# Two delta-rule heads at a time: sample products between the chunk steps, reciprocals in pieces among the level steps, GpSimd masks after VectorE

## What was changed

The products of the samples by their states leave the first chunk step's place and go one head before the second and one head before the third chunk step, into the head's first bank; their turning and their two closing products move with them. The reciprocal of 320 columns becomes four pieces of 80: of the two heads' eight pieces, six are put among the first four level steps and two after the first states; the scaling of both heads follows there. GpSimd makes the level masks' products when both heads' first inverses are done on VectorE, and the low part of the hidden values after the sample masks instead of before. Blank lines are left out.

```diff
@@ GpSimd, gdn_pair
     h = b * 2 + x
     pool.wait_ge(eg_ready, h + 1)
     pool.tensor_tensor(WQ[x][:, 0:NT], qh[x][:, 0:NT], eg[x][:, :], ALU.mult).then_inc(qe_ready, 1)
+if isinstance(b, int) and b == 0:
+    pool.wait_ge(masks_ready, 2)
+pool.wait_ge(l_ready, b * 2 + 2)
+pool.wait_ge(tt_ready, b * 2 + 2)
 for lev in range(5):
     n = 3 if lev < 2 else 2
     for x in range(2):
-        if lev == 0:
-            pool.wait_ge(l_ready, b * 2 + (x + 1))
         pool.tensor_tensor(LV[x][lev].rearrange("p (n t) -> p n t", n=n),
                            LT[x][:, 0:n * P].rearrange("p (n t) -> p n t", n=n),
                            bcast(mlev[lev + 1], n, P), ALU.mult).then_inc(lv_ready, 1)
...
     pool.wait_ge(sv_done, h + 1)
     last = sampled(eg[x][:, SEQ:NT])[:, :, DEC - 1:DEC].to_broadcast([P, NB, P])
     pool.tensor_tensor(sampled(SS[x]), sampled(SS[x]), last, ALU.mult).then_inc(sdec_ready, 1)
-if not (isinstance(b, int) and b == 0):
-    head_lo(b * 2 - 2)
 for x in range(2):
     h = b * 2 + x
...
     pool.tensor_tensor(sampled(VX[x]), bcast(VNs[x], NB, P),
                        mseq.rearrange("p (b t) -> p b t", t=1).to_broadcast([P, NB, P]),
                        ALU.mult).then_inc(vx_ready, 1)
+if not (isinstance(b, int) and b == 0):
+    head_lo(b * 2 - 2)
@@ GpSimd, ahead of the first pair
-pool.wait_ge(masks_ready, 2)
@@ TensorE, gdn_pair
     ins.then_inc(w_done, 1)
     nc.tensor.matmul(T(bb, 0), T(TT[x], 0), T(vp[x], 0), start=True, stop=True).then_inc(u_done, 1)
 for x in range(2):
-    h, bc, bd = b * 2 + x, bank[4 * x + 2], bank[4 * x + 3]
+    bc, bd = bank[4 * x + 2], bank[4 * x + 3]
     pe.wait_ge(vn_ready, b * 8 + (x + 1))
     nc.tensor.matmul(bc[:, 0:P], T(kdec[x], 0), T(VN[x], 0), start=True, stop=True).then_inc(su_done, 1)
     nc.tensor.matmul(bd[:, 0:64], T(VN[x], 0), QT[x][:, 0:64], start=True, stop=True)
+def samples_by_state(x):
+    h, ba = b * 2 + x, bank[4 * x]
     pe.wait_ge(w_ready, h + 1)
     pe.wait_ge(qe_ready, h + 1)
     pe.wait_ge(states_in[x], b * 16 + 16)
     for s_ in range(NB):
         rhs = WQ[x].rearrange("p (n t) -> p n t", n=2)[:, :, SEQ + s_ * DEC:SEQ + (s_ + 1) * DEC]
-        dst = bd[:, SEQ:TW].rearrange("p (n t) -> p n t", n=2)[:, :, s_ * DEC:(s_ + 1) * DEC]
+        dst = ba[:, 0:P].rearrange("p (n t) -> p n t", n=2)[:, :, s_ * DEC:(s_ + 1) * DEC]
         nc.tensor.matmul(dst, SS[x][:, s_ * P:(s_ + 1) * P], rhs, start=s_ == 0, stop=False)
-    nc.tensor.matmul(bd[:, NT:TW], T(vp[x], 2), TT[x][:, SEQ:NT], start=False, stop=True)\
+    nc.tensor.matmul(ba[:, 64:P], T(vp[x], 2), TT[x][:, SEQ:NT], start=False, stop=True)\
         .then_inc(sv_done, 1)
+def turn_samples(x):
+    nc.tensor.transpose(bank[4 * x][0:64, P:2 * P], vsT[x][:, 64:128], ident[:, :]).then_inc(vs_turned, 1)
 for c in range(1, CHUNKS):
     t0, lo = c // 2, c * CHUNK
+    if c == 2:
+        pe.wait_ge(vs_ready, b * 2 + 1)
+    if c < 3:
+        samples_by_state(c - 1)
+    if c == 2:
+        turn_samples(0)
     for x in range(2):
         bb, bd = bank[4 * x + 1], bank[4 * x + 3]
         nc.tensor.matmul(T(bb, c), T(TT[x], t0), T(vp[x], t0), start=True, stop=False)
+        pe.wait_ge(w_ready, b * 2 + (x + 1))
         pe.wait_ge(s_ready, b * 8 + (2 * (c - 1) + x + 1))
         nc.tensor.matmul(T(bb, c), WQ[x][:, NT + t0 * P:NT + (t0 + 1) * P], Sst[x],
                          start=False, stop=True).then_inc(ws_done, 1)
-        if c == 1:
-            pe.wait_ge(vs_ready, b * 2 + (x + 1))
+        pe.wait_ge(qe_ready, b * 2 + (x + 1))
         nc.tensor.matmul(bd[:, lo:lo + CHUNK], Sst[x], WQ[x][:, lo:lo + CHUNK], start=True, stop=False)
-        if c == 1:
-            nc.tensor.transpose(bank[4 * x][0:64, 0:P], vsT[x][:, 64:128], ident[:, :])\
-                .then_inc(vs_turned, 1)
     for x in range(2):
         h, bc, bd = b * 2 + x, bank[4 * x + 2], bank[4 * x + 3]
         pe.wait_ge(vn_ready, b * 8 + (2 * c + x + 1))
+        if c == 3 and x == 0:
+            pe.wait_ge(vs_ready, b * 2 + 2)
         nc.tensor.matmul(bc[:, 0:P], T(kdec[x], t0), T(VN[x], c), start=True, stop=True)\
             .then_inc(su_done, 1)
-        ins = nc.tensor.matmul(bd[:, lo:lo + CHUNK], T(VN[x], c), QT[x][:, lo:lo + CHUNK],
-                               start=False, stop=True)
-        if c == 2:
+        nc.tensor.matmul(bd[:, lo:lo + CHUNK], T(VN[x], c), QT[x][:, lo:lo + CHUNK],
+                         start=False, stop=True)
+        if c == 3 and x == 0:
+            turn_samples(1)
+        if c == 3:
             pe.wait_ge(vns_ready, h + 1)
             nc.tensor.matmul(bd[:, SEQ:NT], ident[:, :], vsT[x][:, 0:64], start=True, stop=False)
-            nc.tensor.matmul(bd[:, SEQ:NT], VNs[x], QT[x][:, SEQ:NT], start=False, stop=True)
-        if c == CHUNKS - 1:
-            ins.then_inc(o_done, 1)
+            nc.tensor.matmul(bd[:, SEQ:NT], VNs[x], QT[x][:, SEQ:NT], start=False, stop=True)\
+                .then_inc(o_done, 1)
 for x in range(2):
     h = b * 2 + x
     pe.wait_ge(vx_ready, h + 1)
@@ VectorE
             S.mark(ins)
     ins.then_inc(diff_ready if dst is dec else diffi_ready, 1)
+def head_invert(h, x, i):
+    dve.wait_ge(osd_ready, h + (x + 1))
+    q = sq[x][:, NT // 4 * i:NT // 4 * (i + 1)]
+    S.mark(vec.reciprocal(q, q))
 def head_scale(h, x):
-    dve.wait_ge(osd_ready, h + (x + 1))
-    S.mark(vec.reciprocal(sq[x][:, 0:NT], sq[x][:, 0:NT]))
     S.wait()
     dve.wait_ge(og_ready, h + (x + 1))
     vec.tensor_tensor(hbuf[x][:, :], hbuf[x][:, :], sq[x][:, 0:NT], ALU.mult).then_inc(h_mid, 1)
@@ VectorE, gdn_pair
+    later = not (isinstance(b, int) and b == 0)
     for x in range(2):
         h, (ba, bb, bc, bd) = b * 2 + x, bank[4 * x:4 * x + 4]
         dve.wait_ge(kk_done, h + 1)
...
             dve.wait_ge(bt_done, b * 8 + (2 * lev + x + 1))
             vec.tensor_tensor(Tm[x][:, 0:w], Tm[x][:, 0:w], bank[4 * x + 3][:, 0:w], ALU.subtract)\
                 .then_inc(tm_ready, 1)
+        if later and x == 1 and lev < 4:
+            head_invert(b * 2 - 2, lev // 2, 2 * (lev % 2))
         dve.wait_ge(tb_done, b * 10 + (2 * lev + x + 1))
         vec.tensor_tensor(TT[x][:, 0:w], TT[x][:, 0:w], bank[4 * x + 2][:, 0:w], ALU.subtract)\
             .then_inc(inv_ready, 1)
+    if later and 2 <= lev < 4:
+        head_invert(b * 2 - 2, lev - 2, 1)
     if lev < 2:
         dve.wait_ge(decay_ready, b * 4 + (lev + 3))
         vec.tensor_tensor(QT[lev], bank[4 * lev + 1][:, 0:NT], deci[lev], ALU.mult).then_inc(qt_ready, 1)
...
         dve.wait_ge(ws_done, b * 6 + (2 * (c - 1) + x + 1))
     vec.tensor_copy(VN[x][r:r + CHUNK, c * P:(c + 1) * P],
                     bank[4 * x + 1][r:r + CHUNK, c * P:(c + 1) * P]).then_inc(vn_ready, 1)
-if c == 0 and not (isinstance(b, int) and b == 0):
+if c == 0 and later:
     dve.wait_ge(stored, b * 64 + 16 * 18)
-if c == 0 and not (isinstance(b, int) and b == 0):
-    head_scale(b * 2 - 2, 0)
+if c == 3:
+    dve.wait_ge(vs_turned, b * 2 + 2)
+    vec.tensor_copy(VNs[1][0:64, :], bank[4][0:64, P:2 * P]).then_inc(vns_ready, 1)
 for x in range(2):
     bc = bank[4 * x + 2]
     dve.wait_ge(su_done, b * 8 + (2 * c + x + 1))
...
             dve.wait_ge(s_ready, b * 8 + (2 * (c - 1) + x + 1))
             vec.scalar_tensor_tensor(out=Sst[x], in0=Sst[x], scalar=eg[x][:, at:at + 1], in1=bc[:, 0:P],
                                      op0=ALU.mult, op1=ALU.add).then_inc(s_ready, 1)
-    if c == 0 and not (isinstance(b, int) and b == 0):
+    if c == 0 and later:
+        head_invert(b * 2 - 2, 0, 3)
+        head_invert(b * 2 - 2, 1, 3)
+        head_scale(b * 2 - 2, 0)
         head_scale(b * 2 - 2, 1)
-    for x in range(2):
-        h = b * 2 + x
-        if c == 0:
-            dve.wait_ge(sv_done, h + 1)
-            vec.tensor_copy(vsT[x], bank[4 * x + 3][:, SEQ:TW]).then_inc(vs_ready, 1)
-        if c == 1:
-            dve.wait_ge(vs_turned, h + 1)
-            vec.tensor_copy(VNs[x][0:64, :], bank[4 * x][0:64, 0:P]).then_inc(vns_ready, 1)
+    if c in (0, 2):
+        x = c // 2
+        dve.wait_ge(sv_done, b * 2 + (x + 1))
+        vec.tensor_copy(vsT[x], bank[4 * x][:, 0:P]).then_inc(vs_ready, 1)
+    if c == 2:
+        dve.wait_ge(vs_turned, b * 2 + 1)
+        vec.tensor_copy(VNs[0][0:64, :], bank[0][0:64, P:2 * P]).then_inc(vns_ready, 1)
 if not last:
     keys(b + 1)
 for x in range(2):
...
     gdn_pair(b)
 S.leave(1, 2)
 gdn_pair(3, True)
+for i in range(4):
+    for x in range(2):
+        head_invert(6, x, i)
 for x in range(2):
     head_scale(6, x)
 out_phase("d_out", 3, plain_add, d_out_banks)
```

More of the change, by code:

```diff
@@ L376, in trunk_kernel @@
         GT_READY, RW_READY_A = 5, 7
-        PAIR_STEPS = 10
+        PAIR_STEPS = 16
         block = ctx.enter_context(nc.Block())
```

## What the kernel has to compute

```python
def chunk_gated_delta(q, k, v, g, beta, s0):   # chunks of 64 (prompt), of 8 (sample)
    gc = jnp.cumsum(gb, axis=-1)
    decay = jnp.exp(jnp.where(incl, gc[..., :, None] - gc[..., None, :], -jnp.inf))
    lmat = jnp.where(strict, jnp.einsum('nbhid,nbhjd->nbhij', k_beta, kb) * decay, 0.0)
    sol = lax.linalg.triangular_solve(lmat + jnp.eye(c), rhs, left_side=True, lower=True, unit_diagonal=True)
    u, w = sol[..., :dv], sol[..., dv:]
    qk = jnp.where(incl, jnp.einsum('nbhid,nbhjd->nbhij', qb, kb) * decay, 0.0)

    def step(s, xs):
        v_new = u_c - w_c @ s
        o_c = (q_c * jnp.exp(g_c)[..., None]) @ s + qk_c @ v_new
        s = s * jnp.exp(g_last) + (k_c * jnp.exp(g_last - g_c)).T @ v_new
        return s, o_c

# and per head, over its 128 channels:  o = rmsnorm(o, o_norm_g) * silu(h @ w_g);  y = o @ w_out
```

## Baseline

| What | us |
| --- | --- |
| Three runs, median (lowest to highest) | 1631.83 (1630.07 to 1638.53) |
| Profiled execution, its own time / its span | 1636.0 / 1634.3 |
| TensorE matmul busy (share of the span) | 1568.7 (96%) |
| VectorE / GpSimd busy | 808.7 (49%) / 1061.5 (65%) |
| Reciprocals on VectorE among the four pairs' records (8) | 17.1 |
| A masked product of 128x384 on VectorE, line 2169, mean | 0.558 |
| Share of the chain that ended last: TensorE / VectorE | 92% / 4% |

### Its profile

How to read it: one execution, slowest core, us unless ns; L and a number is a source line. 1 busy time by engine, 2 the same in 40 slices (tenths; PEclk the granted TensorE clock), 3 DMA queues, 4 the chain that set the end, 5 groups by cost and what they waited for, 6 DMA issues and landing times.

```text
span 1634.3 us, 32514 instructions
## 1 busy us (share of the span) xinstructions
PE 1568.7 (96%) x10386; PEld 1516.7 (93%) x10386; DVE 808.7 (49%) x1758; ACT 713.1 (44%) x1364; POOL 1061.5 (65%) x994
## 2 busy tenths in 40 slices
PE   6999999999999999998999999899899999999997
PEld 5999999998999998885999999899888888999997
DVE  3355554015555314786555531575566676555402
ACT  5555444344444434224544433546433333544432
POOL 5557887754777678551777767666655555677674
PEclk9999999996999999999999999999999899999999
DMA  5334444533444655120466545543511224444353
GB/s 199 121 119 155 151 145 149 152 103 101 153 144 153 161 150 164 58 78 26 139 166 161 158 124 144 174 132 117 167 36 64 77 88 149 142 154 147 119 153 107
DMA packets 87740, 212.47 MB, mean 130 GB/s; under 512 B 25488, under 2 KB 33200, under 8 KB 87536
## 3 DMA queue, kind: packets, MB, share of 16 engines
q1 hardware_dynamic: 87664, 211.49, 42.6%
HBM read 201.80 MB, written 9.66 MB: 129 GB/s over the span
## 4 chain that ended last, share of the span: by engine, by line
PE 92%; DVE 4%; ACT 2%; issue 1%; DMA 1%; POOL 0%; DVEq 0%; SPq 0%; ACTq 0%; POOLq 0%
PE bank L768 25%; PE bank L769 25%; PE bank L770 25%; PE bank L980 3%; PE bank L1135 1%; PE bank L1113 1%; PE bank L1124 1%; DVE sq L2150 1%; PE bank L1021 1%; PE bank L1192 0%; DMA fst<-in_d_st 0%; PE bank L1206 0%; PE bank L1179 0%; PE bank L1207 0%; DMA raw<-in_a_in 0%
## 5 line engine op out<-in xcount | busy, mean ns | idle before, releaser
L574 POOL TENSOR_TENSOR wlo<-raw,whi 128x512 fp32r<-128x512 f32 (+3 forms) x404 | 462.8, 1146 | 425.0 <-ACT whi L1245 385.5
L768 PE MATMUL bank<-Gh,whi 128*128 128x320 f32 x1928 | 606.1, 314 | 21.5 <-DVE Gl L1716 15.9
L769 PE MATMUL bank<-Gl,whi 128*128 128x320 f32 x1928 | 598.4, 310 | 0.0
L770 PE MATMUL bank<-Gh,wlo 128*128 128x320 f32 x1928 | 598.3, 310 | 0.0
L576 POOL TENSOR_TENSOR wlo<-raw,whi 128x512 fp32r<-128x512 f32 (+2 forms) x404 | 480.5, 1189 | 0.0
L1245 ACT ACTIVATE whi<-raw 128x1024 fp32r<-128x1024 f32 (+3 forms) x404 | 375.6, 947 | 52.3 <-PE bank L770 41.6
L768 PEld LDWEIGHTS bank<-Gh,whi 128*128 128x128 f32 x1928 | 364.2, 189 | 26.1 <-issue 18.3
L769 PEld LDWEIGHTS bank<-Gl,whi 128*128 128x128 f32 x1928 | 364.5, 189 | 1.5
L770 PEld LDWEIGHTS bank<-Gh,wlo 128*128 128x128 f32 x1928 | 364.4, 189 | 0.0
L768 PE MATMUL bank<-Hh,whi 128*128 128x320 f32 x912 | 287.9, 316 | 8.0 <-DVE Hl L1709 5.9
L770 PE MATMUL bank<-Hh,wlo 128*128 128x320 f32 x912 | 284.9, 312 | 0.0
(11 more groups left out here) (335 smaller groups left out, 1824.3 us busy)
## 6 DMA issues: line engine op xcount, KB each, us to landing
raw<-in_f_up SPq DMA_DIRECT2D x176, 512.0 KB, 3.5
raw<-in_f_down SPq DMA_DIRECT2D x64, 384.0 KB, 3.2
raw<-in_f_down SPq DMA_DIRECT2D x64, 320.0 KB, 3.3
raw<-in_c_pw SPq DMA_DIRECT2D x24, 512.0 KB, 3.7
raw<-in_a_in SPq DMA_DIRECT2D x16, 512.0 KB, 3.8
raw<-in_d_qk SPq DMA_DIRECT2D x16, 512.0 KB, 3.7
raw<-in_d_vg SPq DMA_DIRECT2D x16, 512.0 KB, 3.7
raw<-in_a_out SPq DMA_DIRECT2D x8, 512.0 KB, 3.5
```

Of the source, the lines that this page charges most:

```text
L574: pool.tensor_tensor(wlo[k][:, 0:half], raw[k][:, 0:half], whi[k][:, 0:half].bitcast(F32), ALU.subtract).then_inc(half_ready, 1)
L768: nc.tensor.matmul(dst, wh, h, start=start and n == 0, stop=False)
L769: nc.tensor.matmul(dst, wh, lo, start=False, stop=False)
L770: ins = nc.tensor.matmul(dst, wl, h, start=False, stop=stop and end and n == len(tiles) - 1)
```

## Measured

About level: a run takes 0.47% less time than it did.

The changed kernel takes 1626.26 us (median of 14 runs, 1622.14 to 1632.03), the kernel before on the same chip 1634.53 us (14 runs): a ratio of 0.9953, 95% interval 0.9938 to 0.9968. The profiled execution has a span of 1626.1 us where it was 1634.3.

The account below looks back on a forecast made before the run. TensorE was taken to bound the heads. A chunk-step gain of 13.6 us, less 6.5 us of costs, plus 1.6 us from the late level masks, made 8.7 us, so 1623 us, range 1616 to 1630.

Parts of the forecast that it names:

- the cause forecast: Chunk steps of the three later pairs: two VectorE reciprocals of 2.141 us stand before state and sample copies TensorE waits for.
- faster by over 0.5%: Whole kernel: the outcome given chance 0.53, against 0.43 for within 0.5% and 0.04 for slower by over 0.5%.
- One step of the mechanism: Chunk steps: sample products fill TensorE's wait for the state copy; no separate size given.
- Chunk steps of pairs 2 to 4: Falling to the first pair's time saves 13.6 us; two pieces and two scalings left there return 0.8 us a pair.
- Level steps: Level steps of the later pairs: the pieces overfill the gaps of the short levels, costing 0.4 us a pair.
- Ends: Pair ends: late sample mask product and hidden split on GpSimd hold VectorE at the next pair's keys, about 1 us a pair.
- Late level masks: Before the first level product: VectorE's subtractions are freed, but the first mask starts later; gain 0.4 us a pair, 1.6 us.

## Afterwards

### Why the prediction was right, and where its terms were off

The stages of a pair are the front (from the key products to the first level product), the level steps, the chunk steps and the end (the new sample states, up to the next pair); the pieces are the quarter reciprocals.

The main cause is that most of the reciprocals left the chunk steps, where they stood ahead of VectorE copies that TensorE waited for. With the reciprocals whole behind the state copies and all else of the change kept, the kernel took 1.0073 of the time before (1.0046 to 1.0099); with the pieces among the level steps as the only change it took 0.9951 (0.9932 to 0.9970), against 0.9953 for the whole change. In the chunk steps of pairs 2 to 4 TensorE's idle time fell from 4.43 us to 0.40. That was the cause forecast, and the time, 1626.26 us, is within the range of 1616 to 1630 and 3 us above the 1623 forecast (which started from 1631.83 us, the median of three runs; fourteen gave 1634.53); the ratio lies just short of the "faster by over 0.5%" that was given the larger chance.

One step of the mechanism was wrong: sample products between the chunk steps were to fill a wait for the copies of the states. In the trace before there was no such wait. TensorE's only one in these stages, all of the 4.43 us, was for the copies of the sample products, behind the second head's reciprocal, and the pieces alone removed it: in that run TensorE was busy for the whole of every chunk stage.

The terms of the sum fared differently:

- Chunk steps of pairs 2 to 4: forecast 13.6 us less, and 2.4 us of that lost to the pieces and scalings left there, so 11.2. Measured 56.18 > 47.63 us, 8.55 less. The remaining pieces and scalings cost a wait of only 0.40 us, in the one pair whose clock stayed full. The mis-sized part is the clock: the forecast took the slow clock to follow from the wait, so that it would go with it. The wait went, and the clock still fell to 0.89 in two of three stages; of the gain 4.03 us is wait (4.43 - 0.40) and the other 4.52 us clock, less what the new order itself costs (0.2 us a pair, by pair 1). Much of the slow clock stayed: 47.63 - 3 x 14.40 - 0.40 = 4.03 us are left in these stages, those 0.2 us a pair among them.
- Level steps: forecast 0.4 us a pair for the pieces. They cost TensorE nothing that shows: at full clock 15.72 us with the pieces alone and 15.73 without; 15.86 in the changed kernel with the pieces and 15.86 without them.
- Ends: forecast about 1 us a pair, for three pairs. Measured 0.41, 1.75 and 1.73 us in pairs 1 to 3 and none in the last, 3.9 us in all. The mechanism was the one forecast: VectorE's key products, 0.49 us alone, took 1.15 to 1.90 us beside GpSimd's late sample masks and the hidden split behind them. With that split moved to where GpSimd was idle the ends of pairs 2 and 3 fell from 6.3 to 4.97 us. The Trainium skill's page "SBUF — State Buffer", section "Who interferes with whom", says that a VectorE instruction with two inputs in SBUF contends with a GpSimd instruction that reads SBUF. The trace agrees: the key product, which has both inputs there, went from 0.49 to 1.89 us while a GpSimd mask of 1.9 us ran, and state additions that read one input from a PSUM bank took 0.68 us before and after, though in the changed kernel a GpSimd product of 0.87 us ran beside them.
- Late level masks: forecast 0.4 us for each of four pairs. With the masks early again the fronts of pairs 2 and 3 were 0.45 us longer and the level steps 0.15 shorter, so 0.3 us. From before to after only 0.16 us of it is left in a front, and the level steps return 0.15.
- Not forecast: the wait for the turned masks left the head of GpSimd's queue, and TensorE's wait ahead of the first key product fell from 5.43 to 2.99 us. In the same trace the front of pair 1 is 0.9 us longer and its level steps, at a clock of 0.93, 1.0 us. In all five runs with the moved wait this stage's clock was 0.84 to 0.94, in the two without it 1.00; the moved wait was not run alone.

That the sum came out, 8.7 us forecast and 8.3 us between the medians, is in part luck. In the two traces the four pairs together give only 4.2 us: the chunk steps gave 2.7 us less than forecast, the ends cost 0.9 us more and the late masks gave back nothing of their 1.6 us, while the 1.2 us for the pieces in the level steps did not come. The other 3.8 us of the span's 8.2 lie ahead of the first key product, where the forecast counted nothing, and 1.4 us of them stand ahead of anything that the change touches.

Open stays whether moving the sample products does any good: with them and the hidden split in their old place the rest of the change took 0.9938 (0.9918 to 0.9958) of the time before, no slower.

### What to carry to other kernels

A long instruction that stands in an engine's queue between two short copies that another engine waits for can be cut into pieces that fit the idle gaps of an earlier stage: here six pieces of 0.63 us there cost TensorE no time at full clock, and they alone brought the whole gain. Before filling a wait, look up which copy it is for: here it was not the one that was to be covered. When work is moved later on one engine, look at what it then runs beside: the later GpSimd work took VectorE's first key product of a head from a mean of 0.49 to 1.18 us, and the ends gave back 3.9 us of the 8.4 that the chunk steps had won. And don't book the slow clock as a part of a wait, to be won back with it: with the pieces alone no wait was left in the chunk steps, and their clock was still 0.81 to 0.89.

### What the hardware showed that was not expected

TensorE's clock fell without any wait in the trace. In the chunk steps of pair 2 of the changed kernel TensorE was busy for all of 16.21 us; it ran at full clock through 16 sample products of 16 columns each, and from 1245.39 to 1248.73 us the granted clock was 0.51, the lower level of 1.2 GHz. Pair 3 ran the same products at 1.00. With the sample products in their old place and the rest of the change kept, the chunk stages, with TensorE busy throughout, took 14.40, 16.02 and 17.64 us at clocks of 1.00, 0.89 and 0.81: the same work. What makes the clock fall in one pair and not in another is not shown. The clock also goes with the times: of the 14 runs of the changed kernel the four with a mean clock of 0.986 or 0.987 took 1622.14 to 1623.74 us, the ten with 0.980 to 0.983 took 1626.02 to 1632.03 us.
